# Rotary embedding of a streaming encoder layer: the half-swap on VectorE in place of a permutation matmul on TensorE

## The chip, the cores and the metric

The kernel runs on one core of a Trainium2 chip. The metric is the device time of one execution in microseconds (us). The core has five engines that run side by side and meet through semaphores: TensorE (PE in the rows, with PEld for its weight loads), VectorE (DVE), ScalarE (ACT), GpSimd (POOL) and SyncE (SP), which here does nothing but issue transfers. Every engine works through its own instructions in order, so an instruction that waits holds up all that stand behind it on the same engine.

## What is computed

One layer of a hybrid encoder for 512 prompt frames and 32 sample frames (T = 544 columns): RMSNorm, one combined projection `z = h @ w_in`, a convolution branch, a differential attention branch with 8 heads, their merge, and a channel mixer with 16384 single-neuron experts. The change touches the rotary embedding of q and k, which follows their RMSNorm:

```python
def rope(x, pos):                      # half = 32, D_HEAD = 64
    ...
    x1, x2 = xf[..., :half], xf[..., half:]
    return jnp.concatenate([x1 * cos - x2 * sin, x2 * cos + x1 * sin], axis=-1)
...
    q = rope(rms_norm(q, p['q_norm_g']), pos)
    k = rope(rms_norm(k, p['k_norm_g']), pos)
```

A head holds two q's (and two k's) of width 64. In the kernel their 128 channels lie on the 128 partitions, so one x1 or x2 is a quarter of 32 partitions, and the swap of x1 and x2 is a swap of neighbouring quarters.

## The kernel before

All products are fp32, each written as three matmuls of rounded parts (high by high, high by low, low by high), so a weight tile passes three engines before TensorE may use it: the transfer `w_raw`, ScalarE's rounding `w_hi` (`hi`, L749) and GpSimd's remainder `w_lo` (`lo`, L686: four subtractions of 512 columns).

The change lies in the first stage, some 1000 us long, which computes the projection head by head: 8 heads of 9 weight units each, two heads to a round of a hardware loop. A unit is 16 steps of k with six matmuls of 272 columns each, accumulated in one of two PSUM buffers (`PV`); VectorE's `evac` copies it out to `zb` and so frees the buffer. The units of a head are q, k, v, the two GLU halves and four gates. The attention of the head is threaded into TensorE's stream by hand: `head_hooks` names the unit and the quarter of it (i, q) behind which a small group of matmuls stands.

For q (i = 0) and k (i = 1) the steps are these, each line's engine in brackets:

- `evac` [VectorE] writes z into `zb`; `z_slot` [ScalarE] then makes its square `sq` (L792), its scaled copy `xg` (L793), and for i = 1 the `w_hi` of the weight unit after next (`next_hi`), which GpSimd's `lo` follows.
- `stats` [TensorE] sums the squares (L1743, recorded at L1711), `std` [ScalarE] takes the root (L773).
- `rot` [TensorE] multiplies `xg` by a signed permutation matrix and leaves the swapped halves in PSUM tile `TO` (recorded at L1711 with `xg` as input).
- `rope` [VectorE] takes the reciprocal of the root (L1112), multiplies `xg` by the cosine (L1116) and the swapped copy by the sine (L1118 to L1120), adds the two (L1122), and multiplies by the reciprocal (L1128). The result is `q_t` or `kn_t`.
- `scores` [TensorE] of query block 0 needs `kn_t` and stands behind the first quarter of unit 3 (L1777); the softmax steps and the products with the values follow in later quarters.

Between these VectorE turns blocks of another weight table, 26 times per two heads (`turn`, L1070): it transposes `u_in` to `u_out`. A turn waits until SP's transfer of the turn before last has landed (`u_rows<-u_out`). On VectorE the order of a head is: turn, evac 0, turn, rope 0, turn, evac 1, turn, rope 1, turn, evac 2, turn, and then the attention. At the start of the program ScalarE issues the transfer of the constants (L756) ahead of its first rounding.

Of the kernel before, what the change touches and what calls it, by code (L numbers as in the profile page):

```python
# [26 lines left out]
P = 128  # L27
TP, TS = 512, 32
T = TP + TS
HT = T // 2  # L30
PAST = 256
# [5 lines left out]
TAPS = 31  # L37
HIST = TAPS - 1
CHUNK = 64
# [14 lines left out]
QT = TP // P  # L54
STEPS = QT + 1
# [26 lines left out]


C_COS, C_SIN, C_ID, C_BLK, C_PERM, C_ONES, C_NEG, C_END = np.cumsum([0, TP, TP, P, P, P, P, 64]).tolist()
L_IOTA, L_IOTA16, L_BLK16, L_END = np.cumsum([0, P, 16, P]).tolist()
(P_G1, P_G2, P_CW, P_CB, P_LG, P_LB, P_QG, P_KG, P_SUB, P_END) = np.cumsum(
    [0, KD, KD, NH * TAPS, NH, NH, NH, 1, 1, 1]).tolist()
# [26 lines left out]
def build(nc, w_all, x_t, consts, late, params, lams, keys_t, past_k, past_v, hist,  # L114
          y_t, k_t, v_n, cst_p, cst_s):
    ctx = ExitStack()
    with ctx:
# [21 lines left out]
        w_hi = wa.take("w_hi", [P, 2, UNITW], F32R)  # L139
        w_lo = wa.take("w_lo", [P, 2, UNITW], F32R)  # L140
        misc = Area(M0, top - M0)
        cst = misc.take("consts_sb", [P, C_END])
        par = misc.take("params_sb", [P, P_END])
        sm = misc.take("small", [P, S_END])
        MT = misc.at
# [27 lines left out]
        e = az.take("e", [P, 2, TP])  # L173
        u = az.take("u", [P, HIST + TP + HIST + TS])
        rs1 = az.take("rs1", [P, T])
        c_run = az.take("c_run", [P, TP + HIST + TS])

        xs = Area(Y0, HALF).take("xs", [P, KD, T])
# [115 lines left out]
        def sem(name):  # L294
            return ctx.enter_context(nc.semaphore(name))
# [14 lines left out]

        zb_full, z_taken = sem("zb_full"), sem("z_taken")
        sq_ready, stat_ready, std_ready = sem("sq_ready"), sem("stat_ready"), sem("std_ready")
        rot_ready, rot_taken, norm_done = sem("rot_ready"), sem("rot_taken"), sem("norm_done")
        vt_ready, v_ready = sem("vt_ready"), sem("v_ready")
        k_stored, v_stored, gate_stored = sem("k_stored"), sem("v_stored"), [sem("gate_stored0"), sem("gate_stored1")]
        past_loaded, hist_loaded, glu_ready, conv_done, cstate_stored = (
# [424 lines left out]
        def _(act):  # L741
# [11 lines left out]
            for k in range(KD):  # L753
                act.wait_ge(x_loaded[k // 4], 16)
                if k == 0:
                    act.dma_start(cst[:, :], consts).then_inc(const_loaded, 16)  # L756
                    act.dma_start(lam_sb[:, :, :], lams).then_inc(const_loaded, 16)
                act.activation(h_hi[:, k, :], xs[:, k, :], ACT.Copy, scale=par[:, P_G1 + k:P_G1 + k + 1])\
                    .then_inc(xhi_ready, 1)
                if k % 2 == 0:  # L760
                    act.activation(xsq[:, k, :], xs[:, k, :], ACT.Square).then_inc(xsq_act, 1)
                if k == 3:
                    hi(0, 0)
            hi(0, 1)
            act.wait_ge(const_loaded, 32)
            act.wait_ge(stat_ready, 1)
            act.activation(rs1[:, :], SV, ACT.Sqrt, scale=1.0 / DM, bias=sm[:, S_EPS:S_EPS + 1]).then_inc(std_ready, 1)
            act.wait_ge(lam_ready, 1)
# [257 lines left out]
        def _(dve):  # L1026
# [24 lines left out]
                                       h_hi[:, k, :].bitcast(F32), ALU.mult, ALU.subtract).then_inc(xlo_ready, 1)  # L1051
            split(1, 1)

            dve.wait_ge(const_loaded, 32)
            own.by(V.tensor_scalar(sm[:, S_SUB:S_SUB + 1], par[:, P_SUB:P_SUB + 1], 1.0 - LAM0, None, ALU.mult))
            own.by(V.tensor_tensor(lam_sb[:, 0:2, :], lam_sb[:, 0:2, :], lam_sb[:, 2:4, :], ALU.mult))
            settle()
# [50 lines left out]

            def rope(h, i):

                dve.wait_ge(std_ready, h * 3 + (i + 3))
                own.by(V.reciprocal(rstd[:, :], rstd[:, :]))  # L1112
                cs = ((slice(0, TP), slice(0, TP)), (slice(TP, T), slice(PAST, PAST + TS)))
                dve.wait_ge(rot_ready, h * 2 + (i + 1))
                for to, fr in cs:
                    own.by(V.tensor_tensor(xg[:, to], xg[:, to], cst[:, fr], ALU.mult))  # L1116
                s0, t0 = C_SIN, TP - HT
                own.by(V.tensor_tensor(sq[:, 0:HT], TO[:, 0, 0:HT], cst[:, s0:s0 + HT], ALU.mult))  # L1118
                own.by(V.tensor_tensor(sq[:, HT:TP], TO[:, 1, 0:t0], cst[:, s0 + HT:s0 + TP], ALU.mult))
                V.tensor_tensor(sq[:, TP:T], TO[:, 1, t0:HT], cst[:, s0 + PAST:s0 + PAST + TS], ALU.mult).then_inc(rot_taken, 1)  # L1120
                dve.wait_ge(rot_taken, h * 2 + (i + 1))
                own.by(V.tensor_tensor(xg[:, :], xg[:, :], sq[:, :], ALU.add))  # L1122
                settle()
                if i == 0:
                    dve.wait_ge(sc_ready, h * STEPS + 1)
                else:
                    dve.wait_ge(k_stored, h * 16 + 1)
                V.tensor_tensor((kn_t if i else q_t)[:, :], xg[:, :], rstd[:, :], ALU.mult).then_inc(norm_done, 1)  # L1128

            def att_max(g, i):  # L1130
                pr = TS if i == QT else P
                keys = PAST + TS if i == QT else (i + 1) * P
                dve.wait_ge(sc_ready, g + 2)
                if i < QT:
                    own.by(V.tensor_copy(S[0:CHUNK, :, i * P + CHUNK:(i + 1) * P],
                                         cst[0:CHUNK, C_NEG:C_NEG + CHUNK].unsqueeze(1).broadcast_to([CHUNK, 2, CHUNK])))
                    settle()
                own.by(V.tensor_reduce(sm[0:pr, S_MX:S_MX + 2], S[0:pr, :, 0:keys], AX.X, ALU.max))
                settle()
                dve.wait_ge(exp_done, g + 1)  # L1140
                V.tensor_scalar(sm[0:pr, S_NM:S_NM + 2], sm[0:pr, S_MX:S_MX + 2], -(DH ** -0.5), None, ALU.mult)\
                    .then_inc(nmax_ready, 1)
# [47 lines left out]
                V.scalar_tensor_tensor(o_lo_st[:, :], oraw[:, :], sub,  # L1190
                                       ohi.bitcast(F32), ALU.mult, ALU.subtract).then_inc(norm_done, 1)

            per_head = 2 * 6 + 4 * STEPS + QT + 1 + (TAPS - 1) + 3
            with dve.Fori(0, NH // 2) as hp:
                own.loop(hp, 2 * per_head)
                turns = iter(range(UZ))
# [411 lines left out]
                V.tensor_copy(acc[:, 8 * (n % 2):8 * (n % 2) + 8, B0:A0].rearrange("p (a b) n -> p a b n", b=4),  # L1608
                              PB_end[n % 2].rearrange("p a (b n) -> p a b n", n=BT))

            ident_v = cst[:, C_ID:C_ID + P]
            dve.wait_ge(row_taken, SLOTS)
            dve.wait_ge(a_g_ready, 1)
            own.by(V.tensor_tensor(w_g[:, :], gate_g[:, :], a_el[:, :], ALU.mult))
# [71 lines left out]
        def _(pe):  # L1686
# [14 lines left out]
                        hooks[x]()  # L1701
                return last

            ident = cst[:, C_ID:C_ID + P]
            blk = cst[:, C_BLK:C_BLK + P]
            perm = cst[:, C_PERM:C_PERM + P]
            ones = cst[:, C_ONES:C_ONES + P]

            def spread(out, m, src, start=True, stop=True):
                for f in range(2):  # L1710
                    last = mm(out[:, f, 0:HT], m, src[:, f * HT:(f + 1) * HT], start=start, stop=stop)  # L1711
                return last

            def first_unit():

                def sums(k0, k1):
                    pe.wait_ge(const_loaded, 32)
                    for k in range(k0, k1, 2):
                        pe.wait_ge(xsq_sum, k // 2 + 1)
                        last = spread(S, ones, xsq[:, k, :], start=(k == 1), stop=(k == KD - 1))  # L1720
                    return last

                pe.wait_ge(lo_ready, 1)
                for k in range(KD):
                    pe.wait_ge(xlo_ready, k + 1)
                    wh, wl = (w[:, 0, k * P:(k + 1) * P] for w in (w_hi, w_lo))
                    for y, (a, b) in enumerate(((wh, h_hi), (wh, h_lo), (wl, h_hi))):
                        for f in range(2):
                            last = mm(PV[0][:, f, :], a, b[:, k, f * HT:(f + 1) * HT],
                                      start=(k == 0 and y == 0), stop=(k == KD - 1 and y == 2))  # L1730
                    if k in (3, 7):
                        sums(k - 2, k + 1)
                    if k == 11:
                        sums(9, KD).then_inc(stat_ready, 1)
                last.then_inc(unit_done, 1)
# [6 lines left out]
                    pe.wait_ge(exp_done, h * STEPS + STEPS + 1)  # L1742
                spread(S, ones if i == 2 else blk, sq).then_inc(stat_ready, 1)  # L1743

            def rot(h, i):
                pe.wait_ge(z_taken, h * 7 + (i + 1))
                if i == 0:
                    pe.wait_ge(o_ready, h * STEPS + 1)
                else:
                    pe.wait_ge(rot_taken, h * 2 + i)  # L1750
                spread(TO, perm, xg).then_inc(rot_ready, 1)

            def values(h, j):
                pe.wait_ge(zb_full, h * ZPH + 5)
                pe.wait_ge(rot_taken, h * 2 + 2)
                for b in range(QT):
                    nc.tensor.transpose(TO[:, 0, b * P:(b + 1) * P], zb[:, j, b * P:(b + 1) * P], ident)
                nc.tensor.transpose(TO[0:TS, 1, 0:P], zb[:, j, TP:T], ident).then_inc(vt_ready, 1)
# [54 lines left out]

            def head_hooks(h, r):
                by = 1 if h == 0 else 0
                at = {(1, 1 + by): lambda: stats(h, 0), (1, 2 + by): lambda: rot(h, 0),
                      (2, 1): lambda: stats(h, 1), (2, 2): lambda: rot(h, 1),
                      (3, 1): lambda: values(h, r % 2)}
                slots = [(i, q) for i in range(3, ZPH) for q in range(4)]
                for s in range(STEPS):  # L1820
                    late = 2 if s == QT - 1 else 0
                    for d, f in ((0, scores), (3 + late, weights_t), (4 + late, mix_values)):
                        key = slots[4 * s + d]
                        old = at.get(key)
                        at[key] = (lambda f=f, s=s, old=old: ((old() if old else None), f(h, s)))
                at[slots[22]] = lambda: stats(h, 2)
                return at
# [354 lines left out]
```

## Time and profile before

| | us |
|---|---|
| median of 3 runs | 3822.79 (3822.02 to 3826.73) |
| the profiled execution | 3819.37 |
| its span | 3817.5 |
| TensorE busy | 3746.0 (98%) |
| VectorE busy | 3014.9 (79%) |
| GpSimd busy | 1292.2 (34%) |
| ScalarE busy | 1103.2 (29%) |

TensorE's granted clock is 0.999 of full over the span. A row of the timeline gives the start, the length, the engine, the line, the operation with output and input, and in brackets the idle time of that engine just before it with what ended it. Rows of one line that follow each other are merged, and xN counts them; a TensorE matmul of two fp32 operands is recorded as two. TensorE's matmuls overlap in their records, so what a group costs is read from the starts around it, not from its length.

### The profile page before, as it was taken

How to read it: one execution, taken by the hardware profiler on the slowest of the kernel's cores; microseconds unless marked ns; L12 is line 12 of the kernel's file. 1: busy time of each engine (PE TensorE's matmuls, PEld its weight loads, DVE VectorE, ACT ScalarE, POOL GpSimd, SP SyncE). 2: the span in 40 equal slices, each digit the busy share in tenths (PEclk: the TensorE clock that was granted, in tenths of full speed). 3: DMA queues.
4: the chain of work that ended last, by engine and by line, in shares of the span. 5: the costliest groups of instructions: out<-in, count | busy, mean ns of one | idle time of the engine just before them, and what ended most of it. 6: DMA issues, size and time to landing. Idle time of an engine off the chain costs nothing.

```text
span 3817.5 us, 66226 instructions
## 1 busy us (share of the span) xinstructions
PE 3746.0 (98%) x24811; PEld 3696.6 (97%) x24811; DVE 3014.9 (79%) x3613; ACT 1103.2 (29%) x1125; POOL 1292.2 (34%) x929
## 2 busy tenths in 40 slices
PE   7999999999999999999999999999999999999999
PEld 7999999999999998999999999999999999999999
DVE  7887788778865544688789999997588888888886
ACT  4333333332321112222333333332222222222221
POOL 4344344333444442455543222223022222222220
PEclk9999999999999999999999999999999999999999
DMA  7889898998889989999989999999889989898995
GB/s 299 289 316 340 312 308 290 338 334 291 302 300 308 368 313 327 381 372 367 370 323 398 381 384 390 375 390 393 300 314 358 359 323 361 324 342 334 342 358 198
DMA packets 451705, 1285.55 MB, mean 337 GB/s; under 512 B 34368, under 2 KB 258368, under 8 KB 343360
## 3 DMA queue, kind: packets, MB, share of 16 engines
q1 hardware_dynamic: 372576, 876.99, 64.1%
q0 software_dynamic: 46080, 335.56, 22.3%
q10 hardware_dynamic: 32832, 70.07, 4.7%
q8 instruction: 140, 2.29, 0.2%
q14 instruction: 77, 0.63, 0.0%
HBM read 1070.18 MB, written 345.75 MB: 371 GB/s over the span
## 4 chain that ended last, share of the span: by engine, by line
PE 58%; issue 24%; POOL 12%; DMA 3%; DVE 2%; ACT 1%; POOLq 0%; SPq 0%; DVEq 0%; ACTq 0%
PE ST L2063 26%; PE ST L1986 18%; POOL w_lo L686 12%; PE PA L1699 8%; PE PA L1986 4%; PE ST L2039 2%; DMA w_raw<-w_all 1%; DMA rows<-u_rows,v_idx 1%; DVE w_lo L1041 1%; DVE h_lo L1050 1%; ACT w_hi L749 1%; PE PA L1948 0%; DMA rows<-v_rows,v_idx 0%; PE PA L1968 0%; DMA gt<-gate_scr 0%
## 5 line engine op out<-in xcount | busy, mean ns | idle before, releaser
L686 POOL TENSOR_TENSOR w_lo<-w_raw,w_hi 128x512 fp32r<-128x512 f32 x588 | 815.0, 1418 | 1076.8 <-ACT w_hi L749 1076.8
L749 ACT ACTIVATE w_hi<-w_raw 128x2048 fp32r<-128x2048 f32 x367 | 702.3, 1914 | 1322.0 <-PE ST L2063 638.5
L2063 PE MATMUL ST<-wt_hi,w_hi 128*128 128x384 f32 x2048 | 684.6, 334 | 1.0 <-DVE w_lo L1041 1.0
L2063 PE MATMUL ST<-wt_hi,w_lo 128*128 128x384 f32 x2048 | 684.1, 334 | 0.0
L2063 PE MATMUL ST<-wt_lo,w_hi 128*128 128x384 f32 x2048 | 684.1, 334 | 0.0
L1041 DVE TENSOR_TENSOR w_lo<-w_raw,w_hi 128x2048 fp32r<-128x2048 f32 x220 | 503.2, 2287 | 146.9 <-ACT w_hi L749 139.4
L1699 PE MATMUL PA<-h_hi,w_hi 128*128 128x272 f32 x2464 | 527.6, 295 | 6.2 <-POOL w_lo L686 5.1
L722 POOL DMA_INDIRECT rows<-v_rows,v_idx x160 | 252.7, 1580 | 790.2 <-DVE PA L1595 717.8
L1699 PE MATMUL PA<-h_hi,w_lo 128*128 128x272 f32 x2464 | 509.9, 288 | 0.0
L1986 PE MATMUL ST<-h_hi,w_hi 128*128 128x384 f32 x1408 | 508.4, 361 | 1.3 <-DVE w_lo L1041 1.3
L1699 PE MATMUL PA<-h_lo,w_hi 128*128 128x272 f32 x2464 | 508.2, 288 | 0.0
L1986 PE MATMUL ST<-h_hi,w_lo 128*128 128x384 f32 x1408 | 475.3, 338 | 0.0
L1986 PE MATMUL ST<-h_lo,w_hi 128*128 128x384 f32 x1408 | 473.4, 336 | 0.0
L1699 PEld LDWEIGHTS PA<-h_hi,w_hi 128*128 128x128 f32 x2464 | 388.1, 188 | 25.4 <-issue 17.2
L722 POOL DMA_INDIRECT rows<-u_rows,v_idx x160 | 197.8, 1236 | 566.1 <-DVE rows L1508 558.8
L1699 PEld LDWEIGHTS PA<-h_lo,w_hi 128*128 128x128 f32 x2464 | 387.1, 188 | 0.0
L2063 PEld LDWEIGHTS ST<-wt_hi,w_hi 128*128 128x128 f32 x2048 | 384.5, 188 | 1.8 <-DVE w_lo L1041 1.6
L1699 PEld LDWEIGHTS PA<-h_hi,w_lo 128*128 128x128 f32 x2464 | 384.9, 189 | 0.0
L2063 PEld LDWEIGHTS ST<-wt_lo,w_hi 128*128 128x128 f32 x2048 | 384.5, 188 | 0.0
L2063 PEld LDWEIGHTS ST<-wt_hi,w_lo 128*128 128x128 f32 x2048 | 384.5, 188 | 0.0
L1595 DVE SCALAR_TENSOR_TENSOR PA<-rows,w_g,PA 128x2048 f32<-128x2048 f32 x158 | 371.0, 2348 | 11.0 <-DMA rows<-v_rows,v_idx 10.4
L1070 DVE STREAM_TRANSPOSE u_out<-u_in 128x2048 f32<-128x2048 f32 x104 | 239.3, 2303 | 110.3 <-DMA u_rows<-u_out 101.3
(285 smaller groups left out, 6131.5 us busy)
## 6 DMA issues: line engine op xcount, KB each, us to landing
w_raw<-w_all SPq DMA_DIRECT2D x368, 1024.0 KB
u_in<-w_all SPq DMA_DIRECT2D x128, 1024.0 KB, 8.6
u_rows<-u_out SPq DMA_DIRECT2D x512, 256.0 KB, 7.6
v_rows<-w_all SPq DMA_DIRECT2D x128, 1024.0 KB, 10.6
a_scr<-gb ACTq DMA_DIRECT2D x128, 192.0 KB
g_scr<-g_st ACTq DMA_DIRECT2D x24, 1024.0 KB
gl_st<-g_scr SPq DMA_DIRECT2D x30, 768.0 KB
a_st<-a_scr SPq DMA_DIRECT2D x30, 768.0 KB
```

What stands on the lines that cost most here:

```text
L686: ins = pool.tensor_tensor(w_lo[:, slot, cols], raw[:, slot, cols], w_hi[:, slot, cols].bitcast(F32), ALU.subtract)
L722: pool.indirect_dma_start(rows[j % NG][:, :], None, table, bass.IndirectOffsetOnAxis(v_idx[:, slot(j):slot(j) + 1], 0))\
L749: act.activation(w_hi[:, slot, :], raw[:, slot, :], ACT.Copy).then_inc(hi_ready, 1)
L1041: V.tensor_tensor(w_lo[:, slot, :], raw[:, slot, :], w_hi[:, slot, :].bitcast(F32), ALU.subtract)\
L1050: V.scalar_tensor_tensor(h_lo[:, k, :], xs[:, k, :], par[:, P_G1 + k:P_G1 + k + 1], h_hi[:, k, :].bitcast(F32), ALU.mult, ALU.subtract).th ...
L1070: V.transpose(u_out[:, i % 2, :].rearrange("p (b k j) -> p k b j", b=4, k=KD), u_in[:, i % 2, :])\
L1595: V.scalar_tensor_tensor(acc_g, rows[j % NG][:, :], w_g[:, bass.ds(col, 1)], acc_g, ALU.mult, ALU.add)\
L1699: last = mm(out[:, f, :], a, rhs, start=(x == 0 and y == 0), stop=(x == n - 1 and y == 2))
L1986: last = mm(dst[n], a, b[:, k, 0:NT], start=(k == 0 and y == 0), stop=(k == KD - 1 and y == 2))
L2039: last = mm(out, oh2[:, sl, :], oh1[:, sl, :], start=True, stop=True)
L2063: last = mm(PB[n % 2][:, k, :], a, r_[b][:, c, :], start=(c == 0 and y == 0), stop=(c == GRP - 1 and y == 2))
```

## The change

The permutation matrix and `rot` on TensorE are gone, and with them the semaphores between `rot` and `rope`. In their place `rope` issues four products of 32 partitions by 544 columns, each of which reads one quarter of `xg` and of the sine table and writes the neighbouring quarter of `rot`, a view of the attention's tile `e`. They, the cosine product and the sum now stand ahead of the wait for the root. The sign of the permutation is folded into the sine table: two instructions at the start negate quarters 1 and 3. Cosine and sine are stored for all 544 columns, so the constants come in six transfers where there was one. `values` waits for `o_ready` where it waited for `rot_taken`.

```diff
-            act.dma_start(cst[:, :], consts).then_inc(const_loaded, 16)
+            for to, fr, n in ((D_COS, C_COS, TP), (D_COS + TP, C_COS + PAST, TS), (D_SIN, C_SIN, TP),
+                              (D_SIN + TP, C_SIN + PAST, TS), (D_ID, C_ID, 2 * P), (D_ONES, C_ONES, P + 64)):
+                act.dma_start(cst[:, to:to + n], consts[:, fr:fr + n]).then_inc(const_loaded, 16)
...
+            for q in (32, 96):
+                sin = cst[q:q + 32, D_SIN:D_SIN + T]
+                own.by(V.tensor_scalar(sin, sin, -1.0, None, ALU.mult))
...
             def rope(h, i):
+                dve.wait_ge(z_taken, h * 7 + (i + 1))
+                dve.wait_ge(tr_ready, h * STEPS + 1)
+                for q in range(4):
+                    to, fr = slice(q * 32, q * 32 + 32), slice((q ^ 1) * 32, (q ^ 1) * 32 + 32)
+                    own.by(V.tensor_tensor(rot[to, :], xg[fr, :], cst[fr, D_SIN:D_SIN + T], ALU.mult))
+                settle()
+                own.by(V.tensor_tensor(xg[:, :], xg[:, :], cst[:, D_COS:D_COS + T], ALU.mult))
+                settle()
+                own.by(V.tensor_tensor(xg[:, :], xg[:, :], rot[:, :], ALU.add))
                 dve.wait_ge(std_ready, h * 3 + (i + 3))
                 own.by(V.reciprocal(rstd[:, :], rstd[:, :]))
-                cs = ((slice(0, TP), slice(0, TP)), (slice(TP, T), slice(PAST, PAST + TS)))
-                dve.wait_ge(rot_ready, h * 2 + (i + 1))
-                for to, fr in cs:
-                    own.by(V.tensor_tensor(xg[:, to], xg[:, to], cst[:, fr], ALU.mult))
-                s0, t0 = C_SIN, TP - HT
-                own.by(V.tensor_tensor(sq[:, 0:HT], TO[:, 0, 0:HT], cst[:, s0:s0 + HT], ALU.mult))
-                own.by(V.tensor_tensor(sq[:, HT:TP], TO[:, 1, 0:t0], cst[:, s0 + HT:s0 + TP], ALU.mult))
-                V.tensor_tensor(sq[:, TP:T], TO[:, 1, t0:HT], cst[:, s0 + PAST:s0 + PAST + TS], ALU.mult).then_inc(rot_taken, 1)
-                dve.wait_ge(rot_taken, h * 2 + (i + 1))
-                own.by(V.tensor_tensor(xg[:, :], xg[:, :], sq[:, :], ALU.add))
                 settle()
...
-            def rot(h, i):
-                ...
-                spread(TO, perm, xg).then_inc(rot_ready, 1)
...
-                pe.wait_ge(rot_taken, h * 2 + 2)
+                pe.wait_ge(o_ready, h * STEPS + 1)
...
-                at = {(1, 1 + by): lambda: stats(h, 0), (1, 2 + by): lambda: rot(h, 0),
-                      (2, 1): lambda: stats(h, 1), (2, 2): lambda: rot(h, 1),
-                      (3, 1): lambda: values(h, r % 2)}
+                at = {(1, 1 + by): lambda: stats(h, 0), (2, 1): lambda: stats(h, 1), (3, 1): lambda: values(h, r % 2)}
```

On VectorE, rope 0 stands in the program of before like this (ISA and REGISTER_ALU rows are waits and their arithmetic, `ST` is the PSUM tensor that holds `TO`):

```order
L1111 ISA
L1112 RECIPROCAL rstd<-rstd 128x544
L1114 ISA
L1116 TENSOR_TENSOR xg<-xg,consts_sb 128x512
L1116 TENSOR_TENSOR xg<-xg,consts_sb 128x32
L1118 TENSOR_TENSOR sq<-ST,consts_sb 128x272
L1119 TENSOR_TENSOR sq<-ST,consts_sb 128x240
L1120 TENSOR_TENSOR sq<-ST,consts_sb 128x32
L1122 TENSOR_TENSOR xg<-xg,sq 128x544
L1032 ISA
L1125 ISA
L1128 TENSOR_TENSOR q_t<-xg,rstd 128x544
```

In the changed program the same place on VectorE reads (lines are those of the changed file, `e` is the tile under `rot`):

```order
L1118 ISA
L1119 ISA
L1122 TENSOR_TENSOR e<-xg,consts_sb 32x544 x4
L1036 ISA
L1124 TENSOR_TENSOR xg<-xg,consts_sb 128x544
L1036 REGISTER_ALU
L1126 TENSOR_TENSOR xg<-xg,e 128x544
L1127 ISA
L1128 RECIPROCAL rstd<-rstd 128x544
L1036 REGISTER_ALU
L1134 TENSOR_TENSOR q_t<-xg,rstd 128x544
```

The reciprocal has moved from the front of rope to behind the sum, and the products that read PSUM have become products of full width that read SBUF alone.

On ScalarE, the start of the program before:

```order
L743 DMA params_sb<-params 128x307
L756 DMA consts_sb<-consts 128x1600
L757 DMA lam_sb<-lams 128x256
L758 ACT_TABLE_LOAD
L758 ACTIVATE h_hi<-xs,params_sb 128x544
```

and the same place on ScalarE in the changed program:

```order
L745 DMA params_sb<-params 128x307
L760 DMA consts_sb<-consts 128x512
L760 DMA consts_sb<-consts 128x32
L760 DMA consts_sb<-consts 128x512
L760 DMA consts_sb<-consts 128x32
L760 DMA consts_sb<-consts 128x256
L760 DMA consts_sb<-consts 128x192
L761 DMA lam_sb<-lams 128x256
L762 ACT_TABLE_LOAD
L762 ACTIVATE h_hi<-xs,params_sb 128x544
```

Five more transfers are issued ahead of ScalarE's first rounding.

## Rows read from the trace of the kernel before

**Rows 1.** Waits of TensorE, 0 to 1200 us: total us, times, longest.

```profile
PE ST L1711 <- ACT sq L792: 8.5, 6, 2.1
...
PE ST L1793 <- DVE e L1154: 4.5, 5, 1.2
```

**Rows 2.** Timeline of TensorE around the first `rot` of head 0.

```profile
54.77 1.08 PE L1711 MATMUL ST<-xg,consts_sb 128*128 128x272 f32 x4
...
55.93 0.41 PE L1699 MATMUL PA<-h_lo,w_hi 128*128 128x272 f32 x2
56.18 0.41 PE L1699 MATMUL PA<-h_hi,w_lo 128*128 128x272 f32 x2
```

**Rows 3.** Timeline of VectorE in head 3: rope 0 to rope 1.

```profile
427.96 2.31 DVE L1070 STREAM_TRANSPOSE u_out<-u_in 128x2048 f32<-128x2048 f32 x1 [7.75 <-DMA u_rows<-u_out]
430.20 3.51 DVE L1112 RECIPROCAL rstd<-rstd 128x544 f32<-128x544 f32 x1
...
435.15 0.72 DVE L1122 TENSOR_TENSOR xg<-xg,sq 128x544 f32<-128x544 f32 x1
436.00 0.73 DVE L1128 TENSOR_TENSOR q_t<-xg,rstd 128x544 f32<-128x544 f32 x1
436.65 2.30 DVE L1070 STREAM_TRANSPOSE u_out<-u_in 128x2048 f32<-128x2048 f32 x1
...
442.44 2.31 DVE L1070 STREAM_TRANSPOSE u_out<-u_in 128x2048 f32<-128x2048 f32 x1 [2.88 <-DMA u_rows<-u_out]
444.67 3.51 DVE L1112 RECIPROCAL rstd<-rstd 128x544 f32<-128x544 f32 x1
...
450.48 0.72 DVE L1128 TENSOR_TENSOR kn_t<-xg,rstd 128x544 f32<-128x544 f32 x1
```

**Rows 4.** Timeline of TensorE in head 3: the second `stats`, then `scores`.

```profile
440.30 1.18 PE L1711 MATMUL ST<-sq,consts_sb 128*128 128x272 f32 x4 [1.63 <-ACT sq L792]
...
451.37 0.49 PE L1777 MATMUL ST<-kn_t,q_t 64*128 64x128 f32 x4
```

**Rows 5.** Timeline of ScalarE in head 3, behind evac 1.

```profile
439.59 0.66 ACT L792 ACTIVATE sq<-zb 128x544 f32<-128x544 f32 x1 [13.10 <-DVE zb L1107]
```

**Rows 6.** Timeline of GpSimd: a later unit of head 0, and head 3.

```profile
117.06 1.79 POOL L686 TENSOR_TENSOR w_lo<-w_raw,w_hi 128x512 fp32r<-128x512 f32 x1
118.82 1.80 POOL L686 TENSOR_TENSOR w_lo<-w_raw,w_hi 128x512 fp32r<-128x512 f32 x1
...
442.77 5.02 POOL L686 TENSOR_TENSOR w_lo<-w_raw,w_hi 128x512 fp32r<-128x512 f32 x4 [16.91 <-ACT w_hi L749]
```

**Rows 7.** Timeline of VectorE beside GpSimd's subtractions: heads 0 and 1.

```profile
117.86 1.61 DVE L1177 SCALAR_TENSOR_TENSOR c_run<-u,params_sb,c_run 128x574 f32<-128x574 f32 x1
...
196.10 1.27 DVE L1116 TENSOR_TENSOR xg<-xg,consts_sb 128x512 f32<-128x512 f32 x1
```

**Rows 8.** Timeline of VectorE in head 2: ropes 0 and 1.

```profile
303.66 3.55 DVE L1112 RECIPROCAL rstd<-rstd 128x544 f32<-128x544 f32 x1 [3.19 <-ACT rstd L773]
...
315.04 2.31 DVE L1070 STREAM_TRANSPOSE u_out<-u_in 128x2048 f32<-128x2048 f32 x1 [1.97 <-DMA u_rows<-u_out]
...
323.61 0.72 DVE L1128 TENSOR_TENSOR kn_t<-xg,rstd 128x544 f32<-128x544 f32 x1
```

**Rows 9.** Timeline of TensorE in head 2: `scores`.

```profile
326.59 0.49 PE L1777 MATMUL ST<-kn_t,q_t 64*128 64x128 f32 x4
```

**Rows 10.** Timeline of TensorE behind the head loop: two waits.

```profile
1061.76 1.15 PE L1711 MATMUL ST<-csq,consts_sb 128*128 128x272 f32 x4 [1.25 <-DVE csq L1261]
1065.24 0.82 PE L1699 MATMUL PA<-o_hi,w_hi 128*128 128x272 f32 x2 [2.33 <-POOL w_lo L686]
```

**Rows 11.** Windows there: us, busy of PE, PEld, DVE, ACT, POOL, granted clock, DMA.

```profile
1065.00:1066.00 1.00, 0.76 (x3) 0.76 (x4) 0.97 (x2) 0.00 (x0) 1.00 (x2) 0.50 1.10 357
1070.00:1071.00 1.00, 1.00 (x6) 1.00 (x6) 0.96 (x2) 0.00 (x0) 1.00 (x2) 0.50 1.09 340
```

**Rows 12.** Timeline of ScalarE's queue at the start: the transfer of the constants.

```profile
7.29 0.35 ACTq L756 DMA_DIRECT2D consts_sb<-consts  x1
```

More of the change, by code:

```diff
@@ L84 @@
 C_COS, C_SIN, C_ID, C_BLK, C_PERM, C_ONES, C_NEG, C_END = np.cumsum([0, TP, TP, P, P, P, P, 64]).tolist()
+D_COS, D_SIN, D_ID, D_BLK, D_ONES, D_NEG, D_END = np.cumsum([0, T, T, P, P, P, 64]).tolist()
 L_IOTA, L_IOTA16, L_BLK16, L_END = np.cumsum([0, P, 16, P]).tolist()
@@ L141, in build @@
         misc = Area(M0, top - M0)
-        cst = misc.take("consts_sb", [P, C_END])
+        cst = misc.take("consts_sb", [P, D_END])
         par = misc.take("params_sb", [P, P_END])
@@ L175, in build @@
         rs1 = az.take("rs1", [P, T])
+        rot = e[:, :, :].rearrange("p c n -> p (c n)")[:, 0:T]
         c_run = az.take("c_run", [P, TP + HIST + TS])
@@ L312, in build @@
         sq_ready, stat_ready, std_ready = sem("sq_ready"), sem("stat_ready"), sem("std_ready")
-        rot_ready, rot_taken, norm_done = sem("rot_ready"), sem("rot_taken"), sem("norm_done")
+        norm_done = sem("norm_done")
         vt_ready, v_ready = sem("vt_ready"), sem("v_ready")
@@ L764, in _ @@
             hi(0, 1)
-            act.wait_ge(const_loaded, 32)
+            act.wait_ge(const_loaded, 16 * 7)
             act.wait_ge(stat_ready, 1)
@@ L1052, in _ @@
             split(1, 1)
-            dve.wait_ge(const_loaded, 32)
+            dve.wait_ge(const_loaded, 16 * 7)
+            for q in (32, 96):
+                sin = cst[q:q + 32, D_SIN:D_SIN + T]
+                own.by(V.tensor_scalar(sin, sin, -1.0, None, ALU.mult))
             own.by(V.tensor_scalar(sm[:, S_SUB:S_SUB + 1], par[:, P_SUB:P_SUB + 1], 1.0 - LAM0, None, ALU.mult))
@@ L1135, in att_max @@
                     own.by(V.tensor_copy(S[0:CHUNK, :, i * P + CHUNK:(i + 1) * P],
-                                         cst[0:CHUNK, C_NEG:C_NEG + CHUNK].unsqueeze(1).broadcast_to([CHUNK, 2, CHUNK])))
+                                         cst[0:CHUNK, D_NEG:D_NEG + CHUNK].unsqueeze(1).broadcast_to([CHUNK, 2, CHUNK])))
                     settle()
@@ L1191, in o_norm @@
                                        ohi.bitcast(F32), ALU.mult, ALU.subtract).then_inc(norm_done, 1)
-            per_head = 2 * 6 + 4 * STEPS + QT + 1 + (TAPS - 1) + 3
+            per_head = 2 * 7 + 4 * STEPS + QT + 1 + (TAPS - 1) + 3
             with dve.Fori(0, NH // 2) as hp:
@@ L1609, in b_back @@
                               PB_end[n % 2].rearrange("p a (b n) -> p a b n", n=BT))
-            ident_v = cst[:, C_ID:C_ID + P]
+            ident_v = cst[:, D_ID:D_ID + P]
             dve.wait_ge(row_taken, SLOTS)
@@ L1702, in product @@
                 return last
[L1704 to L1707, printed above, removed]
+            ident = cst[:, D_ID:D_ID + P]
+            blk = cst[:, D_BLK:D_BLK + P]
+            ones = cst[:, D_ONES:D_ONES + P]
             def spread(out, m, src, start=True, stop=True):
@@ L1716, in sums @@
                 def sums(k0, k1):
-                    pe.wait_ge(const_loaded, 32)
+                    pe.wait_ge(const_loaded, 16 * 7)
                     for k in range(k0, k1, 2):
@@ L1743, in stats @@
                 spread(S, ones if i == 2 else blk, sq).then_inc(stat_ready, 1)
-            def rot(h, i):
[L1746 to L1750, printed above, removed]
-                spread(TO, perm, xg).then_inc(rot_ready, 1)
             def values(h, j):
                 pe.wait_ge(zb_full, h * ZPH + 5)
-                pe.wait_ge(rot_taken, h * 2 + 2)
+                pe.wait_ge(o_ready, h * STEPS + 1)
                 for b in range(QT):
```

## The prediction

> **What bounds the kernel now.** I read the page's first part, then TensorE's waits, then the timelines of one odd head (3) and one even head (2). TensorE is 98% busy, so every microsecond it gains or waits counts, and VectorE at 79% looks as if it had room. The waits say where it has none: of the few that TensorE has in the head loop, six are `stats` waiting for ScalarE's `sq`, 8.5 us in all, and five stand at L1793 behind the softmax, 4.5 us [rows 1]. In head 3 one follows the chain back. TensorE waits 1.63 us until 440.30 for `sq` [rows 4]; `sq` starts at 439.59 as soon as evac 1 is written [rows 5]; evac 1 stands behind the turn at 436.65, that turn behind rope 0, rope 0 behind the turn that had to wait 7.75 us for its transfer [rows 3]. So rope 0 of an odd head lies on TensorE's path already. Rope 1 nearly does: `kn_t` ends at 451.20 [rows 3] and `scores` starts at 451.37 [rows 4], 0.17 us later. The same distance is 0.50 to 0.54 us in heads 0, 1, 5 and 7 and about 2.3 us in heads 2, 4 and 6 (324.33 to 326.59 in head 2) [rows 8, 9].
>
> **What TensorE gains.** A `rot` takes from 54.77 to 55.93, in which one ordinary pair, 0.25 us by the next spacing, also starts [rows 2]: 0.91 us. Sixteen of them are 14.6 us. They are a gain only where TensorE doesn't wait afterwards for what rope makes.
>
> **What rope costs with VectorE alone.** Rope was 6.45 us (430.20 to 436.65) [rows 3]. Now it holds four products, the cosine product, the sum, the reciprocal and the last product. An operation of 544 columns takes 0.72 us; the next starts 0.65 us after it when it needs nothing from it (436.00 to 436.65) and 0.85 us when it does (435.15 to 436.00) [rows 3]. That 32 partitions cost as much as 128 I take from the column count, which is all that the other rows' lengths go by; no row shows a product that moves to another quarter. Between the two spacings for the products: three products of 0.65 or 0.85, the fourth 0.85, the cosine 0.85, the sum 0.65, the reciprocal 3.6, the last product 0.65, so 8.55 or 9.15 us, 2.1 to 2.7 us more than before. I take 2.4, the middle of near ends. The Trainium skill (VectorE: DVE Perf Modes, section Two Vector instructions with no wait between them) says that an instruction whose input or output starts in another group of 32 partitions than the last one's begins only when every earlier one has finished. By it each of the four products pays the long spacing, 2.7 us; no run here shows it yet.
>
> **What rope 1 costs beside GpSimd.** This is the largest term. VectorE operations with two inputs in SBUF and GpSimd's subtractions take turns: where both have work, subtractions start every 1.76 us (117.06, 118.82) instead of every 1.26 (5.02 for four) [rows 6], and one VectorE operation ends in each such period, recorded at 1.61 us [rows 7]. The two-input products of rope before suffered little, since the reciprocal covered the subtractions and three of the products read PSUM: only the first cosine product was caught, 1.27 us against 0.63 [rows 7]. In the changed order the products come first. GpSimd starts 3.2 us after `sq` (439.59 to 442.77) [rows 5, 6], and rope 1 starts at least 2.9 us after evac 1, behind a turn; so one product passes and then the other three and the cosine product alternate with the four subtractions. From the start of rope 1: 0.75 + 4 x 1.76 = 7.8, the sum from 7.9, the reciprocal 0.65 later, the last product 3.6 later and 0.73 long: 12.9 us until `kn_t` stands. Before it was 6.5 us in head 3 (444.67 to 451.20) [rows 3] and 7.0 to 7.4 in the others. So `kn_t` comes 5.5 to 6.4 us later from rope 1 alone, and the unit's `w_lo` 2.0 us later.
>
> **Head by head, at `scores`.** TensorE arrives there earlier than before and waits for `kn_t`; the new start is the old one plus the delay of `kn_t` less the distance it had. Rope 0's extra 2.4 us push evac 1 and with it `stats` in the odd heads (a wait of 1.63 + 0.91 + 2.4 = 4.9 us in head 3), but the next turn waits for its transfer anyway (2.88 us in head 3 [rows 3], 1.84 to 1.99 in heads 1, 5 and 7), so rope 1 starts 0.1 to 0.6 us later at most. In even heads rope 0's products fill the 3.19 us in which VectorE waited for the root [rows 8], partly beside subtractions again; evac 1 moves by about 0.5 to 1.4 us, which the 1.97 us before the next turn hide [rows 8]. The sums are: head 0, 5.9 - 0.5 = 5.4; head 1, 6.3 - 0.5 = 5.8; head 3, 6.4 - 0.2 = 6.2; heads 5 and 7, 5.5 and 5.8; heads 2 and 6, 5.9 - 2.3 = 3.6 each; head 4, 3.2. Together 39 us. Behind `scores` VectorE has a wait of about 2 us for a transfer and is less late than TensorE, so the old waits at L1793 go: 4.5 us back [rows 1]. That leaves +34.6 us.
>
> **The start.** Five more transfers issue ahead of ScalarE's first rounding, 0.35 us each [rows 12]: 1.75 us, which the chain from ScalarE over `h_lo` to TensorE's first unit takes over whole or not at all; I take 1.5. The two negations are no longer than 0.72 us each and lie in front of a wait for ScalarE: nothing to 1 us, of which the 1.5 takes none.
>
> **The clock.** TensorE's granted clock fell once: after waits of 1.25 and 2.33 us with 1.15 us of work between them [rows 10] it stood at 0.50 of full (1.2 instead of 2.4 GHz) for about 6.8 us [rows 11], 3.4 us of lost work. The longest wait inside the head loop, 2.1 us, left it alone [rows 1]. The 4.9 us at `stats` in the odd heads will bring it down, but there TensorE reaches `scores` some 4.5 us ahead of `kn_t`, so the loss is hidden. In even heads the waits are about 1.9 us for `w_lo` and 2.4 for `kn_t`, 3 us apart; I count one fall in four of these heads, 3.4 us, between none and, if every head lost it, 27.
>
> **Sum.** 34.6 + 1.5 + 3.4 = 39.5 us on the profiled execution's 3819.4: 3859. The median of the runs shown stands 3.4 us above it, so 3862.
>
> **Rivals.**
> - The room on VectorE hides everything, and TensorE keeps what it saves: 3822.8 - 14.6 + 1.5 = 3810, faster. VectorE's idle times of 2 to 8 us speak for it; the distance of 0.2 to 0.5 us at `scores` speaks against. It decides if the new rope is no longer than the old, that is if 32 partitions cost well under 0.72 us. 5%.
> - GpSimd doesn't get in between: VectorE's products pass one behind another and the subtractions wait. Then an odd head pays rope's 2.1 to 2.7 us at `stats` and `scores`, head 0 about 1.7, the even heads nothing and gain nothing, and 3 to 4 us of old waits return: +7 plus the start, 3831. For it: the rows that alternate come from another operation, with a per-partition scalar and 574 columns. Against it: the same turn-taking already caught the cosine product [rows 7]. 16%, half of it within 0.2% (7.6 us, about what a measurement of this kernel can tell from no change).
> - The clock falls in every head where nothing hides it: 36.1 + 27 = +63, 3886. For it, waits of 2 to 5 us now stand in every head; against it, in odd heads `kn_t` is still later. 12%.
> - That the matmuls stay in another form is excluded: TensorE's program has 16 fewer groups.
>
> **How the numbers follow.** Forecast 62%, the rivals 5, 16 and 12%, and 5% for more than the third. The range goes from the second rival to the third, 3831 to 3886, and leaves out the first, half the second and the 5% above. Faster by over 0.2%: 0.05. Within: 0.08. Slower: 0.87.
>
> **What would show it.** In the profile after: the four products in rope 1 at 1.3 to 1.8 us each and four subtractions over about 7 us beside them; TensorE waiting for `kn_t` in all eight heads, 1 to 3 us each, and for `sq` some 4 to 5 us in the odd ones; the waits at L1793's successor gone; clock rows at 0.50 inside the head loop; the stages behind the loop unchanged and only later. It is wrong if the products keep to 0.65 to 0.85 us beside GpSimd, if `scores` doesn't wait, or if a transfer takes over as what the turns wait for longer than before.

## The result, and the profile after

The changed kernel takes 3866.1 us (median; 3862.1 to 3870.4), the kernel before 3824.4 beside it: ratio 1.0112, 95% interval 1.0100 to 1.0124, so 38 to 47 us slower. The profiled execution took 3870.4 us, 51.0 more than the one shown of before.

The page of the changed kernel, span and busy time:

```profile
span 3868.2 us, 66137 instructions
PE 3755.2 (97%) x24747; PEld 3706.1 (96%) x24747; DVE 3096.0 (80%) x3615; ACT 1103.7 (29%) x1125; POOL 1287.4 (33%) x929
```

TensorE issues 64 matmuls fewer and yet is busy 9 us longer: part of its work now runs at half clock. VectorE is busy 81 us longer.

Waits of TensorE after, 0 to 1200 us (total, times, longest):

```profile
PE ST L1716 <- ACT sq L796: 24.8, 6, 5.4
PE PA L1734 <- DVE w_lo L1052: 21.9, 1, 21.9
PE ST L1774 <- DVE kn_t L1134: 14.9, 8, 3.2
PE PA L1705 <- POOL w_lo L688: 13.9, 6, 3.6
```

`stats` waits 24.8 us for `sq` instead of 8.5 [rows 1]. `scores` waits for `kn_t` in all eight heads, where it had no such wait. The softmax waits of 4.5 us [rows 1] are gone.

VectorE after, head 3, rope 0 to rope 1 (the same place as [rows 3]; start, duration):

```profile
448.06 2.96 DVE L1122 TENSOR_TENSOR e<-xg,consts_sb 32x544 f32<-32x544 f32 x4
451.05 0.72 DVE L1124 TENSOR_TENSOR xg<-xg,consts_sb 128x544 f32<-128x544 f32 x1
451.81 0.72 DVE L1126 TENSOR_TENSOR xg<-xg,e 128x544 f32<-128x544 f32 x1
452.45 3.55 DVE L1128 RECIPROCAL rstd<-rstd 128x544 f32<-128x544 f32 x1
456.03 0.72 DVE L1134 TENSOR_TENSOR q_t<-xg,rstd 128x544 f32<-128x544 f32 x1
456.68 2.30 DVE L1077 STREAM_TRANSPOSE u_out<-u_in 128x2048 f32<-128x2048 f32 x1
...
460.09 2.31 DVE L1077 STREAM_TRANSPOSE u_out<-u_in 128x2048 f32<-128x2048 f32 x1 [0.51 <-DMA u_rows<-u_out]
462.44 5.89 DVE L1122 TENSOR_TENSOR e<-xg,consts_sb 32x544 f32<-32x544 f32 x4
468.37 1.70 DVE L1124 TENSOR_TENSOR xg<-xg,consts_sb 128x544 f32<-128x544 f32 x1
470.10 0.72 DVE L1126 TENSOR_TENSOR xg<-xg,e 128x544 f32<-128x544 f32 x1
470.74 3.55 DVE L1128 RECIPROCAL rstd<-rstd 128x544 f32<-128x544 f32 x1
474.42 0.73 DVE L1134 TENSOR_TENSOR kn_t<-xg,rstd 128x544 f32<-128x544 f32 x1
```

The same four products take 2.96 us in rope 0 and 5.89 in rope 1. Rope 0 is 448.06 to 456.68, 8.62 us (before 6.45); rope 1 ends at 475.15, 12.7 us after its start (before 6.5). What stands beside rope 1, on GpSimd, and TensorE's two waits in this head (the same place as [rows 4]):

```profile
462.79 6.70 POOL L688 TENSOR_TENSOR w_lo<-w_raw,w_hi 128x512 fp32r<-128x512 f32 x4 [19.04 <-ACT w_hi L751]
```

```profile
460.33 2.18 PE L1716 MATMUL ST<-sq,consts_sb 128*128 128x272 f32 x4 [4.68 <-ACT sq L796]
...
475.20 0.50 PE L1774 MATMUL ST<-kn_t,q_t 64*128 64x128 f32 x4 [2.37 <-DVE kn_t L1134]
```

The four subtractions take 6.70 us instead of 5.02 [rows 6]. `stats` takes 2.18 us instead of 1.18 [rows 4]: behind the wait of 4.68 the granted clock is at 0.50 (the row stands at experiment 6). `scores` of head 3 starts at 475.20, 23.8 us later than before; in heads 0 to 7 the delay grows to 8.5, 15.1, 17.8, 23.8, 27.5, 33.2, 36.6 and 44.4 us.

### The profile page after: what moved, and what is told of

It is laid out like the page before. It is cut to its first block, busy times and chain, and to the rows that moved or that the text cites. A ratio compares the mean times of both kernels' runs of the same rounds, so it can differ in the third digit from the quotient of the medians.

```text
span 3868.2 us, 66137 instructions
## 1 busy us (share of the span) xinstructions
PE 3755.2 (97%) x24747; PEld 3706.1 (96%) x24747; DVE 3096.0 (80%) x3615; ACT 1103.7 (29%) x1125; POOL 1287.4 (33%) x929
## 4 chain that ended last, share of the span: by engine, by line
PE 57%; issue 25%; POOL 12%; DMA 3%; DVE 2%; ACT 1%; POOLq 0%; ACTq 0%; SPq 0%; DVEq 0%
PE ST L2058 25%; PE ST L1981 18%; POOL w_lo L688 12%; PE PA L1705 7%; PE PA L1981 4%; PE ST L2034 2%; DMA rows<-v_rows,v_idx 1%; DMA w_raw<-w_all 1%; DVE w_lo L1045 1%; DVE h_lo L1054 1%; DMA rows<-u_rows,v_idx 1%; ACT w_hi L751 0%; PE PA L1943 0%; DVE PA L1601 0%; PE PA L1963 0%
## 5 line engine op out<-in xcount | busy, mean ns | idle before, releaser
L688 POOL TENSOR_TENSOR w_lo<-w_raw,w_hi 128x512 fp32r<-128x512 f32 x588 | 828.8, 1441 | 1105.5 <-ACT w_hi L751 1105.5
L1601 DVE SCALAR_TENSOR_TENSOR PA<-rows,w_g,PA 128x2048 f32<-128x2048 f32 x158 | 371.1, 2348 | 25.2 <-DMA rows<-v_rows,v_idx 24.8
L724 POOL DMA_INDIRECT rows<-u_rows,v_idx x160 | 186.2, 1164 | 577.1 <-DVE rows L1514 569.7
L1514 DVE SCALAR_TENSOR_TENSOR rows<-rows,PA 128x2048 f32<-128x2048 f32 x128 | 291.8, 2280 | 9.0 <-DMA rows<-u_rows,v_idx 8.6
```

Of the source, the lines that this page charges most:

```text
L688: ins = pool.tensor_tensor(w_lo[:, slot, cols], raw[:, slot, cols], w_hi[:, slot, cols].bitcast(F32), ALU.subtract)
L724: pool.indirect_dma_start(rows[j % NG][:, :], None, table, bass.IndirectOffsetOnAxis(v_idx[:, slot(j):slot(j) + 1], 0))\
L1514: V.scalar_tensor_tensor(buf[:, :], buf[:, :], 1.0, h2_rows, ALU.mult, ALU.mult, accum_out=dot_g[:, bass.ds(j, 1)]).then_inc(row_taken, 1)
L1601: V.scalar_tensor_tensor(acc_g, rows[j % NG][:, :], w_g[:, bass.ds(col, 1)], acc_g, ALU.mult, ALU.add)\
```

## The experiments

Times are medians. Ratios are to the kernel before, run between on the same chip.

**1. The subtractions cut short.** In both kernels GpSimd's subtractions in the head loop are cut to 32 columns. That takes away most of the turn-taking, and also most of the subtractions' own length: in the kernel before, the four in head 3 take 0.89 us instead of 5.02.

```diff
-cols = slice(q * UNITW // 4, (q + 1) * UNITW // 4)
+cols = slice(q * UNITW // 4, q * UNITW // 4 + some)   # some = 32 in the head loop
```

> The kernel before, but in the head loop each of GpSimd's four subtractions covers 32 columns instead of 512, so most of the low parts of those weights are left out. It is the base for the next run. The kernel before hardly meets GpSimd inside rope, so by every theory it changes little: 0 to -10 us (the convolution taps run undisturbed, some waits behind the softmax go), 3814 to 3824 us.

> The changed kernel with the same shortened subtractions (most of the low parts of the head loop's weights left out). Theory (products and subtractions take turns, which is most of the price): 8 to 16 us above the base run with the same cut, that is rope's extra 2.2 us in the odd heads, 2.6 us at the start, and less of the clock. Rival (the longer rope itself on the path is the price, GpSimd has no part): still 35 to 42 us above that base.

Measured: before so cut 3803.6 us, 0.9945 (0.9929 to 0.9962); after so cut 3818.3, 0.9980 (0.9970 to 0.9989). Between them lie 14.7 us, not 42: some 27 us of the loss are there only with the full subtractions. VectorE in rope 1 of head 3, changed kernel cut so:

```profile
442.84 2.96 DVE L1122 TENSOR_TENSOR e<-xg,consts_sb 32x544 f32<-32x544 f32 x4
445.83 0.73 DVE L1124 TENSOR_TENSOR xg<-xg,consts_sb 128x544 f32<-128x544 f32 x1
...
450.91 0.73 DVE L1134 TENSOR_TENSOR kn_t<-xg,rstd 128x544 f32<-128x544 f32 x1
```

The products are back at 2.96 us and rope 1 at 8.8. That the kernel before gains 20.5 us was a miss (0 to 10 expected). How much of it is turn-taking and how much the shorter way to `w_lo` isn't separated. That its depthwise taps take turns too can be seen. The groups of L1177 on VectorE, 0 to 1050 us (busy, mean ns), in the kernel before and in the same cut:

```profile
L1177 DVE SCALAR_TENSOR_TENSOR c_run<-u,params_sb,c_run 128x574 f32<-128x574 f32 x240 | 238.8, 995 | 23.9 <-DVE c_run L1174 1.3
```

```profile
L1177 DVE SCALAR_TENSOR_TENSOR c_run<-u,params_sb,c_run 128x574 f32<-128x574 f32 x240 | 197.0, 821 | 23.9 <-DVE c_run L1174 1.3
```

**2. The order.** The wait for the root and the reciprocal go back in front of the products.

```diff
+dve.wait_ge(std_ready, ...); own.by(V.reciprocal(rstd, rstd))
 for q in range(4): ...
-dve.wait_ge(std_ready, ...); own.by(V.reciprocal(rstd, rstd))
```

> The changed kernel with the wait for the root and the reciprocal put back ahead of the four products; nothing else moves. Theory (the place ahead of the root is what exposes the products to the subtractions): in rope 1 the reciprocal covers the first 3.6 us of them, one or two products alternate instead of four operations, kn_t comes about 1.9 us earlier in each head: 10 to 16 us faster than the changed kernel, 3850 to 3856. Rival (the products cost the same wherever they stand): 3866, or slower, as the even heads lose the idle time before the root that the products filled.

Measured: 3850.4, 1.0068 (1.0051 to 1.0084), 15.7 us less than the change. Rope 1 of head 3 there:

```profile
458.58 3.55 DVE L1121 RECIPROCAL rstd<-rstd 128x544 f32<-128x544 f32 x1 [0.66 <-ACT rstd L777]
462.16 3.70 DVE L1124 TENSOR_TENSOR e<-xg,consts_sb 32x544 f32<-32x544 f32 x4
465.90 0.73 DVE L1126 TENSOR_TENSOR xg<-xg,consts_sb 128x544 f32<-128x544 f32 x1
```

The reciprocal has one input and passes beside the subtractions: it takes 3.55 us as elsewhere, and the four of them, from 458.02, the usual 5.02. Of the products only the first still waits (1.45 us; 3.70 against 2.96 in all). The order costs 16 of the 42 us.

**3. One product in place of four.** The quarters aren't exchanged.

```diff
-for q in range(4): ... V.tensor_tensor(rot[to, :], xg[fr, :], cst[fr, sin], mult)
+V.tensor_tensor(rot[:, :], xg[:, :], cst[:, sin], mult)
```

> The changed kernel with one product of 128 partitions in place of the four of 32, so the halves are not swapped (that part of the rotary is left out). Theory (each product costs as much as one of full width, and each meets a subtraction): rope 0 is 2.2 us shorter, rope 1 about 3.5 to 4 us: +6 to +12 against the kernel before, 3830 to 3836. Rival (the cost is in the order and the waits, not in the number of products): 3855 to 3866.

Measured: 3836.1, 1.0031 (1.0019 to 1.0042), 30 us less than the change. What costs most is that the product is split: rope 1 of head 3 still takes turns, but fewer of them. These 30 us, the 16 of the order and the 27 of experiment 1 overlap and can't be added.

```profile
449.80 1.06 DVE L1120 TENSOR_TENSOR e<-xg,consts_sb 128x544 f32<-128x544 f32 x1
450.89 1.70 DVE L1122 TENSOR_TENSOR xg<-xg,consts_sb 128x544 f32<-128x544 f32 x1
452.63 1.69 DVE L1124 TENSOR_TENSOR xg<-xg,e 128x544 f32<-128x544 f32 x1
```

**4. The start.** The constants come in one transfer.

```diff
-for to, fr, n in (...): act.dma_start(cst[:, to:to + n], consts[:, fr:fr + n])
+act.dma_start(cst[:, :], consts)
```

> The changed kernel with the constants laid out by the host as the tile holds them and fetched in one transfer instead of six. Theory (ScalarE's five more issues delay its first rounding and with it TensorE's first matmul by 2.6 us, all of it on the path): 2 to 3 us less than the changed kernel, first matmul at 19.4 us as before. Rival (the start is limited by the transfers or by VectorE): no change of the total, first matmul at 19.4 but the first waits behind it longer.

Measured: 3860.6, 1.0106 (1.0091 to 1.0122). The interval holds the change's own ratio; the trace is sharper. TensorE's first wait:

```profile
PE PA L1732 <- DVE w_lo L1050: 19.5, 1, 19.5
```

It was 21.9 with six transfers: 2.4 us.

**5. What TensorE's saved work is worth.** First without `rot`, root first, one product without exchange, one transfer; then the same with the exchange, written by ScalarE.

```diff
+for q in range(4): act.activation(rot[to, :], zb[fr, j, :], Copy, scale=...)   # second kernel
+V.reciprocal(rstd, rstd)
+V.tensor_tensor(rot, ..., cst[:, sin], mult)     # 128 partitions
```

> What TensorE's part alone is worth: no permutation matmul, the reciprocal first, one product of 128 partitions without the swap (left out), constants in one transfer; rope is then as long as before. Theory (the odd heads' path runs through VectorE, so TensorE keeps only what it saves in the even heads and a little more): 2 to 8 us faster than the kernel before, 3816 to 3822. Rival (TensorE at 98% is the bound everywhere): all sixteen matmul groups, 14.6 us faster, 3810.

> A version that might beat both: ScalarE, which idles 10 to 13 us in these places, writes the four swapped quarters of the scaled copy; VectorE has one sine product of 128 partitions from SBUF, one cosine product, the sum; the reciprocal stands first; signs and layout come with one transfer. Theory (what matters is VectorE's rope and the subtractions beside it, and ScalarE has room): rope no longer than before, TensorE's matmuls gone, 2 to 8 us faster than the kernel before, 3816 to 3822. Rival (ScalarE's 2.6 us more in front of the root, or of the next rounding, delays rope or the weights): 0 to +15 us against the kernel before.

Measured: 3825.0, 1.0006 (0.9996 to 1.0016), and 3823.1, 1.0001 (0.9992 to 1.0010). Both expected gains of 2 to 8 us missed. VectorE's rope is now no longer than before (all 16 together 105.8 and 105.5 us against 107.6) and TensorE has no `rot`, and still nothing comes of it.

**6. The clock.** Matmuls that nobody reads are put where TensorE waits: in the changed kernel (`filler`), and later in the kernel of 5 without the exchange.

```diff
 def stats(h, i):
+    if i == 1: fill(h, n)      # filler: 28 in odd heads, 20 in head 0, and 12 to 24 ahead of scores; the other: 16
```

> The changed kernel with idle TensorE time filled: 28 matmuls of 272 columns (20 in head 0), whose result nobody reads, ahead of the second stats of the odd heads, and 24 (12 in even heads) ahead of the first scores. Theory (the granted clock's falls behind these waits cost time that nothing hides): no falls to half clock in the head loop, 5 to 12 us less than the changed kernel, 3854 to 3861. Rival (the falls are hidden by the waits that follow): 3866, or a little above.

> The kernel with no rotation on TensorE, root first, one product without the exchange (rotary result not the reference's), with 16 extra matmuls whose result nobody reads ahead of the second `stats` of head 0 and of the odd heads, about 2.0 us, inside the wait of 2.5 us. It takes away the falls of the granted clock alone, not the wait: 7 stretches at half clock, 27.2 us in all up to 1100 us, of which before has 6.8. If the clock is what eats the saved work: half of 20.4 us = up to 10 us, 3815 to 3819. If it is the wait at `stats` (13.6 us against 8.5) and what stands behind it: 3822 to 3826.

Measured: 3862.7, 1.0104 (1.0089 to 1.0119), not to be told from the change; and 3825.9, 1.0006 (0.9997 to 1.0015), the same as without the filling. The granted clock (the next to last number but one) in head 3, changed kernel and then filled:

```profile
459.00:463.00 4.00, 2.67 (x8) 2.21 (x9) 3.46 (x3) 3.38 (x4) 0.21 (x1) 0.50 1.01 334
```

```profile
455.00:462.00 7.00, 5.94 (x45) 5.56 (x44) 6.38 (x5) 2.03 (x3) 0.00 (x0) 1.00 1.03 363
```

In the loop the stretches at half clock go from 11 (51 us) to 5 (17 us), and in the kernel without `rot` from 6 (24 us) to 1 (3.4 us); the time stays. The second is the clean case, as TensorE still waits for `sq` behind the filling (3.4 us in all). There some 10 us of lost work come back. In the profiled execution the loop ends 4.6 us earlier for it (1033.97 against 1038.52 us), but the median gains nothing. In the changed kernel the filling overshoots: `scores` starts 0.6 to 2.1 us behind `kn_t`, 11.5 us over the eight heads, which may hide a gain of that size.

**7. The place of `stats`.** If the saved work is lost in the wait for `sq`, ordinary matmuls moved into that wait should bring it out.

```diff
-(2, 1): lambda: stats(h, 1)
+(2, 2 if r or not h else 1): lambda: stats(h, 1)     # in the kernel before, rot(h, 1) moves along
```

> The kernel with no rotation on TensorE, the root taken first and one product without the quarters exchanged (so its rotary result is not the reference's), with the second `stats` of head 0 and of the odd heads issued one hook, four steps of the unit, later. Theory: without `rot` TensorE only reaches `stats` earlier, waits there 2.5 us in each odd head for `sq`, and its granted clock falls behind that wait; ordinary matmuls put into the wait remove both, and the gain ends where `scores` would wait for `kn_t`, which in head 3 stood 2.2 us ahead of it. 4 odd heads x 2.0 us and about 1 in head 0: 3825 - 9 = 3816 us (3812 to 3820), TensorE's waits at `stats` under 1 us each. Rival: the wait comes back in full at `scores` or for `w_lo`: 3823 to 3827.

> The kernel in which ScalarE writes the four exchanged quarters, with the second `stats` of head 0 and of the odd heads one hook later. ScalarE's root waits behind its rounding of the next weights anyway (442.12 to 444.01 in head 3), so `kn_t` should not come later. `kn_t` stood 1.2 us ahead of `scores` in head 3, so each odd head gains about 1.2 us, head 0 up to 3: 3823 - 6 = 3817 us (3813 to 3821), which would be the fastest that computes everything. Rival: ScalarE's root, and with it `kn_t`, comes later, or TensorE waits elsewhere: 3822 to 3827.

> The kernel before, with the second `stats` and `rot` of head 0 and of the odd heads one hook later: the same move without anything taken from TensorE. `kn_t` ended 0.2 to 0.5 us ahead of `scores` there, so what is saved at `stats` (1.4 to 2.1 us each) is waited for at `scores`: at most 0.5 us a head, 3821 to 3824 us. If the later place by itself is what gains, whatever TensorE has saved: 3815 to 3818.

Measured: 3824.2, 1.0005 (0.9996 to 1.0014); 3824.3, 1.0003 (0.9994 to 1.0012); 3824.6, 0.9999 (0.9990 to 1.0008). The theory falls, its rival holds. Waits of TensorE without `rot` and with `stats` late, 0 to 1300 us:

```profile
PE PA L1701 <- POOL w_lo L688: 21.7, 7, 3.6
...
PE ST L1712 <- ACT sq L794: 1.0, 1, 1.0
```

The wait for `sq`, 13.6 us in the kernel of 5, is down to 1.0, and that for `w_lo` has grown from 6.0 to 21.7. Where it comes from, in head 3, is on four engines:

```profile
437.09 2.30 DVE L1075 STREAM_TRANSPOSE u_out<-u_in 128x2048 f32<-128x2048 f32 x1
439.32 0.68 DVE L1112 TENSOR_TENSOR zb<-PA,rs 128x544 f32<-128x544 f32 x1
```

```profile
440.04 0.66 ACT L794 ACTIVATE sq<-zb 128x544 f32<-128x544 f32 x1 [13.25 <-DVE zb L1112]
440.61 0.73 ACT L795 ACTIVATE xg<-zb,params_sb 128x544 f32<-128x544 f32 x1
441.24 1.90 ACT L751 ACTIVATE w_hi<-w_raw 128x2048 fp32r<-128x2048 f32 x1
```

```profile
443.22 4.98 POOL L688 TENSOR_TENSOR w_lo<-w_raw,w_hi 128x512 fp32r<-128x512 f32 x4 [17.07 <-ACT w_hi L751]
```

```profile
448.25 0.52 PE L1701 MATMUL PA<-h_hi,w_hi 128*128 128x272 f32 x2 [3.27 <-POOL w_lo L688]
```

Rope 0, turn, evac 1, `sq`, `xg`, the rounding of the next weights, their low parts, and then TensorE's next unit: `sq` was only the first thing on this chain for which TensorE waited. A wait that is spared there comes back, 3.3 us long, at the chain's end. Before, evac 1 let `sq` start at 439.59 [rows 5] and the subtractions at 442.77 [rows 6], so the chain ended at 447.8 there and ends at 448.2 here: taking `rot` from TensorE doesn't shorten it.

No version that computes everything is faster than the kernel before.

## Why the prediction was right, and where it wasn't

**Direction and size** held: 3862 forecast, 3866 measured. The first two rivals fall. GpSimd does get in between, and what TensorE saves is worth nothing. That the sum came so close is in part luck: it has 34.6 us for the heads, where 40.6 were measured, and part of that is made up by 3.4 us for the clock, of which no run shows a cost.

**Rope with VectorE alone.** The four products go 0.75 us apart (448.06 to 451.05), between the two spacings 0.65 and 0.85. Each is 0.71 to 0.72 us long and starts 0.03 to 0.04 us behind the end of the last, though no wait stands between them. Rope costs 2.17 us more, taken was 2.4. The Trainium skill's rule (VectorE: DVE Perf Modes, section Two Vector instructions with no wait between them) agrees in kind: an instruction in another group of 32 partitions waits until the earlier ones are done. The 2.7 us worked out beside it were too much: no spacing of 0.85 occurs here, and even the sum, which needs the cosine product's result, starts 0.76 us after it (451.05 to 451.81). That 32 partitions cost as much as 128 held: 2.96 us for four against 0.72 for one of full width.

**Rope 1 beside GpSimd.** Forecast 12.9 us to `kn_t` in head 3, measured 12.7, with the alternation as described, and experiments 1 and 2 take it away from either side. In heads 1 and 7 two products pass first and the sum takes the fourth turn, with the same length. The Trainium skill (SBUF — State Buffer, section Who interferes with whom) says that a VectorE instruction with two SBUF inputs contends with a GpSimd instruction that reads SBUF; the trace agrees, 1.70 us beside the subtractions and 0.73 without.

**Head by head.** The steps at `scores` are 5.9 (without the start's 2.6), 6.5, 2.7, 6.1, 3.6, 5.7, 3.4 and 7.8 us, against 5.4, 5.8, 3.6, 6.2, 3.2, 5.5, 3.6 and 5.8: 41.7 against 39.1. The waits for `sq` in odd heads, forecast at 4.9 in head 3, are 4.7 to 5.4. Head 7 is the largest miss: there the turn behind evac 1, which waited 1.99 us before, found its transfer already landed. So rope 0's delay passed on, and rope 1 starts 39.2 us later than before, 2.6 more than `scores` of head 6; it is no longer than elsewhere (12.7). The step that failed is the 4.5 us of softmax waits that were taken off this sum. They did go, but they are no gain: the end of the loop stands 43.2 us later, 40.6 without the start, where this term had 39.1 - 4.5 = 34.6. That is 6 us too low, 2.6 from the heads and the rest from the 4.5. That TensorE reached the next chain earlier and waited there fits what experiments 5 to 7 show of time that it is given.

**The start** was mis-sized: 1.5 us taken, 2.4 to 2.6 measured. Issues back to back cost more than the single one of [rows 12]. ScalarE's queue after:

```profile
7.37 2.82 ACTq L760 DMA_DIRECT2D consts_sb<-consts  x6
10.23 0.49 ACTq L761 DMA_DIRECT2D lam_sb<-lams  x1
```

Six take 2.82 us, 0.47 each; the prediction took 0.35. The chain takes it over whole.

**The clock.** It falls far oftener than counted, in every head, as the third rival said, but not at that rival's price of 27 us. Six of the eleven stretches lie ahead of `scores`, in heads 1, 2, 3, 4, 5 and 7. There `scores` still waits for `kn_t` afterwards (0.86 us in heads 2 and 4, 1.36 to 2.37 in the others), so their lost work fits into that wait. Five follow the wait at `scores`, in heads 0, 1, 3, 5 and 6, with 17 us at half clock, so 8.5 us of lost work. Experiment 6 takes these five away and ends 3.4 us lower, which is not clear of noise, with the overshoot named there. So the 3.4 us of the sum aren't shown to be a cost; nor is it shown that these five cost nothing.

**Behind the loop** "unchanged and only later" missed in the profiled execution: the delay grows from 43.2 to 50.7 us at the end, with two more falls of the clock. Of the four runs two are at 3862, which the loop's delay alone would give on the profiled execution of before (3819.4 + 43.2 = 3862.6); on the median of before it gives 3867.6. The kernel before scatters by as much (3822.0 to 3826.7 beside these runs), so whether the change costs anything there stays open.

**One sentence of the reasoning was wrong without harm**: "TensorE is 98% busy, so every microsecond it gains or waits counts". The kernels without `rot` in experiments 5 to 7 give it 14.6 us (16 times 0.91 [rows 2]) and get nothing. Waiting counts; gaining doesn't, as the chain through `w_lo` ends no earlier. What paces that chain in turn stays open. The subtractions have a part in it: with the short ones of experiment 1 the waits of TensorE in the head loop of the kernel before (for `sq` and `e`) fall from 17.6 to 3.4 us. Whether that is their length or the taps' turns, and what part the transfer has that the first turn waits 8 us for, wasn't tried.

## What to carry to other kernels

An engine at 98% isn't by that the bound: before taking work off it, follow the chain behind its small waits to the end, as another loop of the same period may take over each gain. An operation with two SBUF inputs placed beside GpSimd's work costs 1.7 us instead of 0.7 here, so let such operations be few and put one-input work (a reciprocal) over GpSimd's stretch. Price a split by instructions, not by elements: four products of 32 partitions cost four of 128.

## What the runs showed of the hardware that was not expected

VectorE and GpSimd take turns in the kernel before already: a tap costs 995 ns on average and 821 with the short subtractions, with which the kernel is 20.5 us, 0.5%, faster. Taking five of six stretches at 1.2 GHz out of a loop, 20 of 24 us, gained nothing in the median. And taking 16 rotations, some 14.6 us, off a matrix engine that is 98% busy gained nothing either (3825.0 and 3823.1 us against 3823.3).
